# Keys and values of the first segment from 384 columns, and the sample's attention weighed two heads at a time

**Profile.** The page is one execution under the profiler, slowest core; times in us unless marked ns, Lnnn a source line. Parts: engine busy times, 40 slices in busy tenths (PEclk is TensorE's granted clock), DMA queues, the critical chain, the costliest instruction groups (busy, mean ns, idle before and its releaser), DMA issues.

```text
span 818.6 us, 9466 instructions; the slowest of 8 cores (800.6 to 818.6 us)
## 1 busy us (share of the span) xinstructions
PE 660.8 (81%) x2890; PEld 426.2 (52%) x2890; DVE 498.9 (61%) x1462; ACT 297.2 (36%) x705; POOL 270.9 (33%) x233
## 2 busy tenths in 40 slices
PE   5898999989999899797558767777777877767586
PEld 4897889857788777553224324243333333323232
DVE  5689672257999698524447564665746556456343
ACT  6566762314542244333113314333132231413124
POOL 4035240000242545421413333423435334353341
PEclk9999999999999999999878979989989889896999
DMA  8553729557769898999996999999999989999995
GB/s 254 139 158 116 221 60 292 161 202 253 248 210 323 271 332 278 299 289 302 312 347 230 334 346 328 342 307 345 337 342 338 334 310 315 347 295 325 311 356 221
DMA packets 49205, 227.79 MB, mean 278 GB/s; under 512 B 7394, under 2 KB 10722, under 8 KB 32900
## 3 DMA queue, kind: packets, MB, share of 16 engines
q0 software_dynamic: 27936, 167.78, 61.5%
q1 hardware_dynamic: 21220, 59.41, 22.6%
HBM read 226.52 MB, written 0.66 MB: 278 GB/s over the span
## 4 chain that ended last, share of the span: by engine, by line
PE 43%; DMA 28%; DVE 11%; issue 9%; ACT 5%; POOL 4%; SPq 0%; DVEq 0%; POOLq 0%; ACTq 0%
DMA rows<-in_experts,idx 17%; PE tr L1379 16%; PE acc L914 14%; DMA urows<-in_experts,idx_p 4%; POOL rows L771 3%; DMA vrows<-in_experts,idx_p 3%; DVE junk L2597 2%; ACT a L1927 2%; DMA bias<-in_bias_s 2%; PE acc L1353 2%; DVE xcb L2300 1%; DVE urows L2560 1%; PE sc L914 1%; DVE h_lo L2234 1%; PE tr L1263 1%
## 5 line engine op out<-in xcount | busy, mean ns | idle before, releaser
L1379 PE MATMUL tr<-rows,diag 128*128 128x512 f32 x512 | 265.7, 678 | 104.5 <-ACT diag L1933 104.5
L2597 DVE SCALAR_TENSOR_TENSOR junk<-rows,hf_s 128x1024 f32<-128x1024 f32 x128 | 155.8, 1226 | 159.7 <-DMA rows<-in_experts,idx 159.2
L1379 PEld LDWEIGHTS tr<-rows,diag 128*128 128x128 f32 x512 | 108.7, 218 | 251.2 <-issue 131.3
L771 POOL DMA_INDIRECT rows<-in_experts,idx x126 | 150.9, 1198 | 256.0 <-PE tr L1379 201.4
L914 PE MATMUL acc<-h_hi,w_hi 128*128 128x462 f32 (+1 forms) x272 | 105.9, 389 | 12.3 <-DVE h_lo L2234 8.8
L914 PE MATMUL acc<-h_lo,w_hi 128*128 128x462 f32 (+1 forms) x272 | 101.2, 372 | 0.0
L914 PE MATMUL acc<-h_hi,w_lo 128*128 128x462 f32 (+1 forms) x256 | 95.1, 372 | 0.0
L750 POOL DMA_INDIRECT urows<-in_experts,idx_p x32 | 37.6, 1176 | 145.7 <-DVE idx_p L2497 91.7
L914 PEld LDWEIGHTS acc<-h_hi,w_hi 128*128 128x128 f32 x272 | 52.7, 194 | 23.0 <-DVE h_lo L2234 8.8
L1924 ACT ACTIVATE a<-dots 128x4 f32<-128x4 f32 (+2 forms) x38 | 7.7, 203 | 142.1 <-DVEq L2600 141.9
L914 PEld LDWEIGHTS acc<-h_lo,w_hi 128*128 128x128 f32 x272 | 52.8, 194 | 3.5
(11 more groups left out here) (345 smaller groups left out, 883.8 us busy)
## 6 DMA issues: line engine op xcount, KB each, us to landing
wraw<-in_w_in SPq DMA_DIRECT2D x40, 512.0 KB, 5.3
stream<-in_w_query SPq DMA_DIRECT2D x16, 512.0 KB, 9.4
wq<-in_w_query SPq DMA_DIRECT2D x16, 512.0 KB, 25.5
wo_p<-in_w_out SPq DMA_DIRECT2D x8, 512.0 KB, 7.9
wo<-in_w_out SPq DMA_DIRECT2D x8, 512.0 KB, 8.9
xraw<-in_xT SPq DMA_DIRECT2D x8, 462.0 KB, 6.6
bias<-in_bias_s SPq DMA_DIRECT2D x8, 288.0 KB, 7.5
rows<-in_experts,idx POOLq DMA_INDIRECT x126, 11.1
```

Source lines behind the costliest of these rows:

```text
L771: pool.indirect_dma_start(out=rows[p % RING][:], out_offset=None, in_=experts, in_offset=bass.IndirectOffsetOnAxis(ap=idx[:, n, j:j + 1], ...
L1379: mm = pe.matmul(st_y[:, h * 512:(h + 1) * 512], diag[:, p % RING], rows[p % RING][:, D + h * 512:D + (h + 1) * 512], start=False, stop=(p ...
L2597: own.add(dve.scalar_tensor_tensor(junk[:, p % 2], rows[p % RING][:, 0:D], 1.0, hf["s"][:], ALU.mult, ALU.mult, accum_out=dots[:, n, j:j + ...
```

**Timings so far.**

| | us |
|---|---|
| median of 3 runs | 815.86 (813.2 to 820.16) |
| the profiled execution's own time | 820.76 |
| its span on the slowest core | 818.6 |
| TensorE busy in it | 660.8 (81%) |
| VectorE busy in it | 498.9 (61%) |
| ScalarE busy in it | 297.2 (36%) |

**Computes.**

```python
proj = h @ w_in                                  # h: tokens x 1024
q, k, v, z, xbc, dt_raw = jnp.split(proj, ...)   # 8 heads of 64
scores = einsum(q, k) * 64**-0.5                 # keys: 8 grid rows around the query's
probs  = softmax(where(col_in, scores + bias, -inf))
out    = einsum(probs, v)                        # then w_out, expert retrieval, norms
```

**Change tried.** The keys and values of the first segment are no longer projected from all 420 columns. Each product becomes two into one PSUM bank: one over the 256 prompt tokens without their halos, and one over the core's own 128 sample tokens. For values, the own tokens become the weights and the weight block moves, so that this part comes out with tokens on partitions, and its transpose falls away. The evictions follow. In the sample's attention two heads are now weighed in turn, step by step, into the two halves of one PSUM tile, with one eviction for both; the calls move in the program's order.

```diff
+            def key_products(g, k):
+                u_ = GROUPS[g][0]
+                for i, (wi, hj) in enumerate(PRODUCTS):
+                    weight, h = w_part(wi, u_)[:, k * P:(k + 1) * P], h_[0][hj][:, k]
+                    last = k == KD - 1 and i == len(PRODUCTS) - 1
+                    own_h = h[:, S_AT + HALO:S_AT + HALO + CH_S]
+                    pe.matmul(bank_of(g)[:, 0:KEYS_P], weight, prompt_tokens(h[:, 0:S_AT]), start=(k + i == 0), stop=False)
+                    by_dim = KIND[g] == "k"
+                    mm = pe.matmul(bank_of(g)[:, KEYS_P:KEYS_P + CH_S], weight if by_dim else own_h, own_h if by_dim else weight,
+                                   start=False, stop=last)
+                return mm
...
+                by = key_products if s_ == 0 and KIND[g] in "kv" else products
                 for k in range(part * HALF_K, (part + 1) * HALF_K):
-                    mm = products(g, k)
+                    mm = by(g, k)
...
             def turn_v_first(i):
-                for c in range(3):
+                for c in range(2):
                     mm = pe.transpose(to[:, c * P:(c + 1) * P], vst1[:, i % 2, c * P:(c + 1) * P], idm)
...
-                if kind == "s":
-                    pe.wait_ge(t_taken, t_count(("turn", n, 1)))
-                    pe.wait_ge(t_taken, t_count(("v", 2, i // 2)))
-                    rows_ = slice(HD * (i % 2), HD * (i % 2) + HD)
-                    for t_ in range(WINDOW):
-                        w_ = key_rows(t_)
-                        v_ = vO[:, i // 2, rows_] if t_ == 0 else vN[0:w_, i // 2 % 2, t_ - 1, rows_]
-                        mm = pe.matmul(to[rows_, 0:CH_S], v_, probsT_of(n)[0:w_, t_ * P:(t_ + 1) * P],
+            def weigh_pair(b):
+                to = t_open(("oo", b))
+                pe.wait_ge(t_taken, t_all([("turn", NP + 2 * b + e, 1) for e in range(2)]))
+                pe.wait_ge(t_taken, t_count(("v", 2, b)))
+                for t_ in range(WINDOW):
+                    w_ = key_rows(t_)
+                    for e in range(2):
+                        rows_ = slice(HD * e, HD * e + HD)
+                        v_ = vO[:, b, rows_] if t_ == 0 else vN[0:w_, b % 2, t_ - 1, rows_]
+                        mm = pe.matmul(to[rows_, 0:CH_S], v_, probsT_of(NP + e)[0:w_, t_ * P:(t_ + 1) * P],
                                        start=(t_ == 0), stop=(t_ == WINDOW - 1))
...
-                    act.activation(vst1[:, i % 2, 0:KEYS_P].rearrange("p (c w) -> p c w", w=CH_P), prompt_tokens(src[:, 0:S_AT]), ACT.Copy)
-                    act.activation(vst1[:, i % 2, KEYS_P:KEYS_P + CH_S], src[:, S_AT + HALO:S_AT + HALO + CH_S], ACT.Copy
-                                   ).then_inc(act_taken, 1)
+                    act.activation(vst1[:, i % 2], src[:, 0:KEYS_P], ACT.Copy)
+                    act.wait_ge(t_taken, t_count(("rt", 0)))
+                    if i == 0:
+                        act.wait_ge(t_done, T_AT[("yd", "p")] + 1)
+                    act.activation(vO[:, i], src[:, KEYS_P:KEYS_P + CH_S], ACT.Copy, scale=by_token[:, 2:3]).then_inc(act_taken, 1)
...
+            def take_pair(b):
+                name = ("oo", b)
+                dve.wait_ge(t_done, T_AT[name] + 1)
+                dve.tensor_copy(mixS[:, b], t_bank(name)[:, 0:CH_S]).then_inc(x_taken, 1)
...
-            weigh(2)
+            weigh_pair(0)
             project(46, 0)
             project(46, 1)
             turn_v_rest(2)
-            weigh(3)
             spread_prompt(2)
             score(8)
             turn(5)
             turn(6)
-            weigh(4)
-            weigh(5)
+            weigh_pair(1)
             spread_prompt(3)
             score(9)
-            weigh(6)
             turn(7)
             project_out(0)
-            weigh(7)
+            weigh_pair(2)
```

More of the change, by code:

```diff
@@ L54 @@
 SEG_AT, SEG_N = [0, NEAR, NEAR + PART], [NEAR, PART, PART]
-OWN_KEYS = WIDE_S - HALO
 TILES = [4, 6, 6]
@@ L285, in encoder_layer @@
         bown, cT, zT, qT = sb("bown", [P, 2, OWN_W]), sb("cT", [P, 2, OWN_W]), sb("zT", [P, 4, OWN_W]), sb("qT", [P, 4, OWN_W])
-        kO, kN, kP = sb("kO", [P, 4, OWN_KEYS]), sb("kN", [P, 2, PART]), [sb(f"kP{i}", [P, 2, KEYS_P]) for i in range(2)]
-        vst1, vst2 = sb("vst1", [P, 2, KEYS_P + CH_S]), sb("vst2", [P, PART])
+        kO, kN, kP = sb("kO", [P, 4, CH_S]), sb("kN", [P, 2, PART]), [sb(f"kP{i}", [P, 2, KEYS_P]) for i in range(2)]
+        vst1, vst2 = sb("vst1", [P, 2, KEYS_P]), sb("vst2", [P, PART])
         vO, vN, v_p = sb("vO", [P, 4, P]), sb("vN", [P, 2, 4, P]), [sb(f"vp{i}", [P, 2, 2 * P]) for i in range(2)]
@@ L1201, in weigh @@
             def weigh(n):
-                kind, i = UNITS[n]
+                i = UNITS[n][1]
                 to = t_open(("o", n))
-                if kind == "s":
-                    pe.wait_ge(t_taken, t_count(("turn", n, 1)))
-                    pe.wait_ge(t_taken, t_count(("v", 2, i // 2)))
-                    rows_ = slice(HD * (i % 2), HD * (i % 2) + HD)
-                    for t_ in range(WINDOW):
-                        w_ = key_rows(t_)
-                        v_ = vO[:, i // 2, rows_] if t_ == 0 else vN[0:w_, i // 2 % 2, t_ - 1, rows_]
-                        mm = pe.matmul(to[rows_, 0:CH_S], v_, probsT_of(n)[0:w_, t_ * P:(t_ + 1) * P],
-                                       start=(t_ == 0), stop=(t_ == WINDOW - 1))
[L1213 to L1223, removed]
@@ new lines, in weigh @@
+                pe.wait_ge(t_taken, t_count(("turn", n, 0)))
+                pe.wait_ge(t_taken, t_all([("v", 1, 2 * i + e) for e in range(2)]))
+                for j in range(4):
+                    h = 4 * i + j
+                    rows_ = slice(HD * (h % 2), HD * (h % 2) + HD)
+                    at = (j // 2) * CH_P
+                    for t_ in range(2):
+                        mm = pe.matmul(to[rows_, at:at + CH_P], v_p[i][:, t_, j * HD:(j + 1) * HD],
+                                       probsT_of(n)[:, t_ * P + 32 * j:t_ * P + 32 * j + CH_P],
+                                       start=(t_ == 0), stop=(t_ == 1))
@@ new lines, in weigh @@
+                t_close(mm)
+            def weigh_pair(b):
[8 more added lines that the diff above has]
+                        mm = pe.matmul(to[rows_, 0:CH_S], v_, probsT_of(NP + e)[0:w_, t_ * P:(t_ + 1) * P],
+                                       start=(t_ == 0), stop=(t_ == WINDOW - 1))
@@ L1312, in project_out @@
                         pe.wait_ge(*evicted(max(g for g in range(NG) if BANKS[g] == bank)))
-                pe.wait_ge(x_taken, t_all([("o", NP + 2 * k + e) for e in range(2)], "V"))
+                pe.wait_ge(x_taken, t_count(("oo", k), "V"))
                 for half in range(2):
@@ L1588, in _ @@
             turn(8)
-            weigh(9)
             project_out_early(1)
-            weigh(8)
+            weigh_pair(3)
             project_out(1)
@@ L1810, in v_first @@
                 for t_ in range(2):
-                    act.activation(v_p[i // 2][:, t_, i % 2 * P:(i % 2 + 1) * P], t_bank(name)[:, t_ * P:(t_ + 1) * P], ACT.Copy,
-                                   scale=by_token[:, t_:t_ + 1])
-                act.activation(vO[:, i], t_bank(name)[:, 2 * P:3 * P], ACT.Copy, scale=by_token[:, 2:3]).then_inc(t_taken, 1)
+                    ins = act.activation(v_p[i // 2][:, t_, i % 2 * P:(i % 2 + 1) * P], t_bank(name)[:, t_ * P:(t_ + 1) * P], ACT.Copy,
+                                         scale=by_token[:, t_:t_ + 1])
+                ins.then_inc(t_taken, 1)
             def v_rest(i):
@@ L1818, in v_rest @@
                 if i >= 2:
-                    act.wait_ge(t_done, t_last([("o", NP + 2 * (i - 2) + e) for e in range(2)]))
+                    act.wait_ge(t_done, T_AT[("oo", i - 2)] + 1)
                 act.wait_ge(t_taken, t_count(("rt", 1)))
@@ L1842, in probs_out @@
                 if n >= NP + 2:
-                    act.wait_ge(t_done, T_AT[("o", n - 2)] + 1)
+                    act.wait_ge(t_done, T_AT[("oo", (n - 2 - NP) // 2)] + 1)
                 full = min(keys(n), 4 * P)
@@ L2284, in evict @@
                     keep, own_keys = kP[i // 2][:, i % 2], kO[:, i]
-                    n = own_keys.shape[1]
-                    dve.tensor_tensor(own_keys, src[:, S_AT + HALO:S_AT + HALO + n], rstd[:, S_AT + HALO:S_AT + HALO + n], ALU.mult)
-                    dve.tensor_tensor(keep.rearrange("p (c w) -> p c w", w=CH_P), prompt_tokens(src[:, 0:S_AT]),
+                    dve.tensor_tensor(own_keys, src[:, KEYS_P:KEYS_P + CH_S], rstd[:, S_AT + HALO:S_AT + HALO + CH_S], ALU.mult)
+                    dve.tensor_tensor(keep.rearrange("p (c w) -> p c w", w=CH_P),
+                                      src[:, 0:KEYS_P].rearrange("p (c w) -> p c w", w=CH_P),
                                       prompt_tokens(rstd[:, 0:S_AT]), ALU.mult).then_inc(taken, 1)
@@ L2465, in take @@
             def take(n):
-                kind, i = UNITS[n]
+                i = UNITS[n][1]
```

(18 more changed lines are left out.)

**After the run.** The edit cost 1.5% of the run time.

| | before | after |
|---|---|---|
| median | 814.53 us (4 runs) | 828.75 us (4 runs) |
| ratio after to before | | 1.0146, 95% interval 1.0085 to 1.0207 |
| span of the slowest core in the profiled execution | 818.6 us | 822.7 us |
| median span of the eight cores in it | 810.3 us | 818.0 us |
| TensorE busy, instructions | 660.8 us, 2890 | 666.7 us, 3078 |

The kernel became 1.5% slower, some 12 us of 815. Ratios leave out executions in which the cores of one die ran at a visibly lower clock than the others.

The account below looks back on a forecast made before the run. The prediction took TensorE to set the pace where the change acts, busy 59.29 of 60 us. It summed 815.9 + 31 (short products) - 5 (weighing and transposes) - 5 (DMA waits) to about 836 us, range 811 to 848 us.

Parts of the forecast that it names:

- The gain from 36 fewer columns: First segment's keys and values, 192 products: dropping 36 columns of each saves 2.9 us, but makes two products with a load each.
- The long product: Keys' and values' projection: the product of 256 columns should take 0.12 us.
- the price of the short product: Keys' and values' projection: 128 columns likeliest cost 0.23 us, the pair 0.35 against 0.19 us, 31 us more over 192.
- The prediction's own lower bound: Keys' and values' projection: if only a 0.10 us load bound the short product, the addition would be 6 us.
- Four transposes, about 1 us: Transposes taken away by the change, with four evictions: about 1 us saved.
- The weighing: Sample's attention, 40 products, about 10 us: overlapping column halves save some 4 us, but four of eight heads wait for partners.
- Some 5 us of the addition should vanish in waits for DMA further on: After the projections, on or near TensorE's path: some 5 us of the added time is absorbed by DMA waits.
- The rival: Short product costs 0.07 us, the pair the old 0.19 us; weighing and transposes save 5 us: 811 us; no own chance.

**Why the prediction came out right in direction, and too high in size.**

The main cause of the 1.5% is the second product in each slice of the keys' and values' projection (a slice is one of the eight parts of the contraction; there are 8 blocks of 8 slices with 3 products each, 192 in all). A pair of 256 and 128 columns starts every 0.244 us, where one product of 420 columns started every 0.191 us: 192 x 0.053 us = 10.2 us, on TensorE, which was busy for 59.29 of 60 us there. The stretch with these blocks, from the first product of the core's own 168 columns to the prompt's output projection, grew from 118.2 to 127.5 us (median of the cores). With one product of 384 columns in place of the pair and everything else of the change kept, the ratio to the kernel before was 0.9931 (0.9904 to 0.9958); with the pair and without the new weighing of two heads at a time it was 1.0108 (1.0048 to 1.0169); with both, 1.0146 (1.0085 to 1.0207).

Point by point:

- The forecast was 836 us (its terms add up to 836.9), slower, within 811 to 848 us; measured were 828.75 us. The gain from 36 fewer columns is not enough to pay for another product and its load: that step held. Part of the nearness is luck: 21 us too much for the short products stand against 5 us that were taken off for waits and did not vanish, and some 2 us too much taken off for the transposes and the weighing.
- The long product was put at 0.12 us. With two products of 256 columns in a slice it is 0.125 us each: held.
- The step that missed is the price of the short product. The prediction took as likeliest "nearly that, 0.23 us, by its load or its passes", by likeness to a float32 product of 128 columns, and so 31 us more. It costs 0.12 us in the pair, and the sum of the 192 is 10.2 us: 21 us too much. It is not a matter of the columns that move: with 64 in the short product the pair still took 0.244 us, with 256 it took 0.250 us. The prediction's own lower bound, a load of 0.10 us and 6 us in all, was much nearer than its likeliest case. The price could be read in the trace of the kernel before: there float32 products with 128 weight columns and only 8 moving columns leave a record, with its load, every 0.110 us, and with 77 weight columns and one moving column every 0.066 us. The float32 product leaves two records, each 0.12 us, and an fp32r product leaves one; a price by records instead of by products would have given 0.12 us for the short product, and 192 x (0.12 + 0.12 - 0.19) = 10 us.
- "Four transposes, about 1 us" were 0.4 us, four of 0.11 us.
- The weighing was to save "some 4 us" if the column halves overlap. They overlap wholly: two heads take 1.39 us where one took 1.38, which frees 5.6 us of TensorE. Between the last projection and the scores of the last head (15.3 us before and after) nothing of that is left, as the transfer of a bias table decides that starts at the projections' end (12.8 us before on one core, 12.1 us after on another). Behind it two of the four pairs are left, 2.8 us; the median of that stretch fell by only 1.6 us, with a granted clock of 0.85 to 0.90 after against 0.88 to 1.00 before, and by 3.0 us on the core whose clock was nearly the same (0.88 and 0.89). In the whole time the weighing is not resolved: with the weighing alone changed, the one execution in which every core had a clock of 0.91 or more took 813.84 us, beside 814.35 and 815.42 us of the kernel before.
- "Some 5 us of the addition should vanish in waits for DMA further on": not seen. By the median of the cores the last projection product came 9.2 us later (327.0 to 336.2 us), about all of the 9.4 us, and the last expert row's product 7.8 us later (803.0 to 810.8 us). The 1.4 us that came off in between are no more than the weighing's part.
- The rival, that the pair would cost the old 0.19 us and the kernel end at 811 us, is refuted by the 0.244 us.

In the Trainium skill, "TensorE: Matmul & The Clock Gate", section "LDWEIGHTS (loading the stationary operand)", a load takes the number of its columns over 1.2 GHz, whatever the rows. For 128 columns the page's rule makes 107 ns, called an estimate here; the smallest spacing measured, 0.112 us for 128 and 128 columns, agrees with it. By the same rule 77 and 105 weight columns make 64 and 88 ns, estimates too; measured were 66 and 84 ns.

What stays open: that the floor is the load is shown in float32, where the spacing fell from 0.110 to 0.084 and 0.066 us with 128, 105 and 77 weight columns; no run changed the weight columns of the fp32r products themselves. The terms read from the traces, 10.2 us less 0.4 for the transposes and 2.8 for the two pairs, make 7.0 us, an estimate, and the last expert row's product came 7.8 us later; the times grew by 12 us (7 to 17 by the interval), and what the other 4 or 5 us are is not shown. The kernel with one product of 384 columns came 0.7% under the one before, 5.7 us. That is about what its trace saves on TensorE: 3.0 us in the first stretch, where the busy time was 110.5 us against 113.4 on a core at the full clock, and 2.8 us for two pairs. But its first stretch was only 0.9 us shorter there (117.0 against 117.9 us), so where the rest came off is not shown. Last, the granted clock behind the bias transfer had a median over the cores of 0.87 to 0.90 in the five traces with the new weighing and of 0.92 to 0.94 in the three without it; that the new weighing lowers it is not shown.

**What to carry to other kernels.**

Before a product is cut in two to skip unused columns, compare what the columns save with the floor of one more product (about 0.11 us here with 128 weight columns): one product of 384 columns in place of 420 saved 16 ns (0.175 against 0.191 us), and cutting these 384 into 256 and 128 cost 69 ns. To price a short product, look in the trace for products with the same number of weight columns and few moving ones. Here fewer columns paid in one piece and not in two. Two products with 64 output rows each, issued in turn into the two column halves, take the time of one; count such a gain only where no transfer decides when the next step starts.

**What the runs showed of the hardware that was not expected.**

- The spacing of fp32r products with 128 weight columns does not fall below about 0.11 us: 0.244 us for a pair of 256 and 64 columns as for 256 and 128, 0.224 us for 128 and 128. In float32, with one or eight moving columns, a record and its load start every 0.066, 0.084 and 0.110 us for 77, 105 and 128 weight columns.
- Moving data read in eight strided pieces of 32 columns costs little: 0.244 us a pair against 0.230 us contiguous.
- Two streams of float32 products in the two column halves overlapped wholly, 20 records in 1.39 us against 10 in 1.38 us, without a wait or a gap put in by hand.
- Durations of single records mislead here: the short product's record is 0.23 us long and its load's 0.19 us, while pairs start every 0.244 us. Starts, counted over many, gave the price.
